# The last stage's residual rows and gate rows are loaded into buffers of the experts stage

**Profile.** The page is one execution under the profiler, slowest core; times in us unless marked ns, Lnnn a source line. Parts: engine busy times, 40 slices in busy tenths (PEclk is TensorE's granted clock), DMA queues, the critical chain, the costliest instruction groups (busy, mean ns, idle before and its releaser), DMA issues. The chain is left out here.

```text
span 3234.5 us, 53278 instructions
## 1 busy us (share of the span) xinstructions
PE 2813.3 (87%) x20047; PEld 2495.5 (77%) x20047; DVE 1841.6 (57%) x3831; ACT 1206.3 (37%) x2126; POOL 759.5 (23%) x1203
## 2 busy tenths in 40 slices
PE   6999999878999687869983399999999999999970
PEld 2888788656777576758872399999999999999970
DVE  6666433235555688834546656666666666666635
ACT  3522133213555444323330244444444444444422
POOL 4243000016554446710010001111111111111111
PEclk8999999988999898979985599999999999999995
DMA  7377622438886313143322445555555555555528
GB/s 294 91 244 223 202 89 96 161 89 196 190 197 135 114 42 102 50 139 116 107 112 85 158 157 184 184 183 183 183 183 183 183 183 183 183 183 183 183 54 344
DMA packets 325567, 514.01 MB, mean 159 GB/s; under 512 B 57818, under 2 KB 215650, under 8 KB 323842
## 3 DMA queue, kind: packets, MB, share of 16 engines
q1 hardware_dynamic: 293042, 410.18, 40.1%
q0 software_dynamic: 20256, 67.65, 7.8%
q10 hardware_dynamic: 12096, 33.94, 2.8%
HBM read 404.96 MB, written 122.52 MB: 163 GB/s over the span
## 5 line engine op out<-in xcount | busy, mean ns | idle before, releaser
L2698 DVE TENSOR_TENSOR ex_wlow<-ex_w,ex_whigh 128x2048 fp32r<-128x2048 f32 x192 | 440.1, 2292 | 159.3 <-ACT ex_whigh L2638 159.1
L2638 ACT ACTIVATE ex_whigh<-ex_w 128x2048 fp32r<-128x2048 f32 x192 | 367.0, 1912 | 253.2 <-DMA ex_w<-in_w_up 141.5
L2518 POOL DMA_INDIRECT ff_rows<-ex_YR,ex_sel_out x32 | 82.3, 2572 | 1079.6 <-DVE ex_YC L2690 1074.8
L2526 PE MATMUL ex_Y<-ex_hs_high,ex_whigh 128*128 128x272 f32 x1024 | 302.3, 295 | 17.1 <-DVE ex_hs_low L2714 17.1
L2526 PE MATMUL ex_G<-ex_xs_high,ex_whigh 128*128 128x272 f32 x1024 | 301.1, 294 | 2.3 <-DVE ex_xs_low L2682 2.3
L2528 PE MATMUL ex_G<-ex_xs_high,ex_wlow 128*128 128x272 f32 x1024 | 297.4, 290 | 0.0
L2526 PE MATMUL ex_U<-ex_xs_high,ex_whigh 128*128 128x272 f32 x1024 | 296.9, 290 | 0.0
L2528 PE MATMUL ex_U<-ex_xs_high,ex_wlow 128*128 128x272 f32 x1024 | 296.6, 290 | 0.0
L2528 PE MATMUL ex_Y<-ex_hs_high,ex_wlow 128*128 128x272 f32 x1024 | 296.5, 290 | 0.0
L2527 PE MATMUL ex_G<-ex_xs_low,ex_whigh 128*128 128x272 f32 x1024 | 295.3, 288 | 0.0
L2527 PE MATMUL ex_U<-ex_xs_low,ex_whigh 128*128 128x272 f32 x1024 | 294.9, 288 | 0.0
(11 more groups left out here) (386 smaller groups left out, 7335.8 us busy)
## 6 DMA issues: line engine op xcount, KB each, us to landing
ex_w<-in_w_gate SPq DMA_DIRECT2D x64, 1024.0 KB, 5.3
ex_w<-in_w_up SPq DMA_DIRECT2D x64, 1024.0 KB, 7.7
ex_w<-in_w_down SPq DMA_DIRECT2D x64, 1024.0 KB, 7.0
hg_rows<-hg_pool_rows SPq DMA_DIRECT2D x68, 256.0 KB, 2.9
hp_w<-in_ada_w SPq DMA_DIRECT2D x64, 256.0 KB, 3.7
at_k_high<-key_parts SPq DMA_DIRECT2D x64, 256.0 KB, 4.2
hg_pool_rows<-hp_res ACTq DMA_DIRECT2D x34, 384.0 KB, 2.5
hp_w<-in_w_in SPq DMA_DIRECT2D x48, 256.0 KB, 3.1
```

What stands on the lines that cost most here:

```text
L2518: pool.indirect_dma_start(ff_d, bass.IndirectOffsetOnAxis(ap=sel_out[0:n, i:i + 1], axis=0), src, None, compute_op=ALU.add).then_inc(s_sc, 16)
L2526: nc.tensor.matmul(out, wh, xh, start=start, stop=False)
L2638: nc.scalar.activation(h, v, ACT.Copy).then_inc(s_high, 1)
L2698: nc.vector.tensor_tensor(l, v, h, ALU.subtract).then_inc(s_low, 1)
```

**Starting point.**

| what | before |
|---|---|
| time, median of 3 | 3240.25 us (3238.38 to 3246.21) |
| profiled execution: its time, its span | 3236.21 us, 3234.5 us |
| PE, DVE, ACT, POOL busy in the span | 2813.3, 1841.6, 1206.3, 759.5 us |
| first transfer of `finish` issued | 3159.37 us |
| last store issued | 3230.98 us |

**Computes.**

```python
def rms_norm(x, g):
    xf = x.astype(jnp.float32)
    y = xf * lax.rsqrt(jnp.mean(jnp.square(xf), axis=-1, keepdims=True) + EPS)
    return (y * g.astype(jnp.float32)).astype(x.dtype)
...
        ff = _expert_choice_ffn(u, w_router[l], w_gate[l], w_up[l], w_down[l])
        x = x + g2 * rms_norm(ff, norm_post_ffn[l])
        return x, k, v, s_f, s_b
```

**Patch.** The gate rows get a buffer of their own in `experts`. Behind the last weight load SyncE loads them, and then, as each weight buffer has been split for the last time, four tiles of the residual into it, and two more into the buffer of gathered rows: 14 of 17 tiles. `finish` no longer opens buffers of its own: it runs inside the scope of `experts`, and takes `ff` tiles into dead high parts of the weights, the three remaining residual tiles (one transfer, behind the `ff` load of tile 4) into dead low parts, and results into dead result buffers. An `ff` buffer is reused after the multiplication instead of after the addition. ScalarE issues the store of a tile after the square of the tile two ahead, instead of one ahead. Clearing of semaphores and a barrier between the two stages are gone.

```diff
--- before.py
+++ after.py
...
-def experts(nc, g, a, xn_d, ff_d):
+def experts(nc, g, a, gates, x1_d, xn_d, ff_d, out):
...
         W = m.sb("ex_w", [P, LOADS, 4 * KD * P])
+        G2 = m.sb("ex_gate", [P, 2, D])
...
+        s_x1, s_g2 = [sem(f"x1_{i}") for i in range(LOADS + 1)], sem("g2")
...
+                def x1_tiles(dst, t, n, done):
+                    sp.dma_start(dst, x1_d[t * P:(t + n) * P, :].rearrange("(t p) d -> p t d", p=P)).then_inc(done, 16)
+
                 over_experts(sp, body)
+                sp.dma_start(G2[:, :, :], gates[1].partition_broadcast(P)).then_inc(s_g2, 16)
+                for i in range(LOADS):
+                    sp.wait_ge(s_low, UNITS * (E_N - 1) + 2 * (CHUNKS - LOADS + i) + 2)
+                    x1_tiles(W[:, i, :].rearrange("p (t d) -> p t d", d=D), 4 * i, 4, s_x1[i])
+                sp.wait_ge(s_tx, KD * E_N)
+                x1_tiles(XG[:, :, :], 4 * LOADS, 2, s_x1[LOADS])
...
+        def x1_early(t):
+            return W[:, t // 4, (t % 4) * D:(t % 4 + 1) * D] if t < 4 * LOADS else XG[:, t - 4 * LOADS, :]
+
+        finish(nc, x1_d, ff_d, out, m, G2, s_g2, x1_early, s_x1, WH, WL, YR, yT, xs)
+
+
+def finish(nc, x1_d, ff_d, out, m, G2, s_g2, x1_early, s_x1, WH, WL, YR, yT, xs):
+
+    R, EARLY = 4, 14
+    rows_in = lambda buffer, i, n: buffer[:, i:i + n, :].rearrange("p u (t d) -> p (u t) d", d=D).bitcast(F32)
+    ff, x1_late = rows_in(WH, 0, 2), rows_in(WL, 0, 2)
+    sums = yT[:, :, :].rearrange("p d c -> p (d c)")
+    y = [YR[:, 0, :], YR[:, 1, :], sums[:, 0:D], sums[:, D:2 * D]]
+    sq = xs[:, :, :].rearrange("p k c -> p (k c)")[:, 0:D]
+    st, mh = m.sb("fi_stats", [P, TILES]), m.sb("fi_mh", [P, 1])
+    sem = lambda x: m.sem("fi_" + x)
+    s_mh, s_q, s_c, s_r, s_t, s_y, s_late = map(sem, ("mh", "q", "c", "r", "t", "y", "late"))
+    s_in, s_o = [sem(f"in{i}") for i in range(R)], [sem(f"o{i}") for i in range(R)]
+
+    def y_rows(t):
+        return out["y_sample"][0, t * P:(t + 1) * P, :] if t < LAT_TILES else out["y_prompt"][0]
+
+    with nc.Block() as block:
+        @block.sync
+        def _(sp):
+            for t in range(TILES):
+                if t >= R:
+                    sp.wait_ge(s_t, t - R + 1)
+                sp.dma_start(ff[:, t % R, :], ff_d[t * P:(t + 1) * P, :]).then_inc(s_in[t % R], 16)
+                if t == R:
+                    sp.dma_start(x1_late[:, 0:TILES - EARLY, :],
+                                 x1_d[EARLY * P:TILES * P, :].rearrange("(t p) d -> p t d", p=P)).then_inc(s_late, 16)
+
+        @block.gpsimd
+        def _(pool):
+            nc.gpsimd.memset(mh[:, :], -0.5).then_inc(s_mh, 1)
+            pool.wait_ge(s_mh, 1)
+            for t in range(TILES):
+                v = st[:, t:t + 1]
+                pool.wait_ge(s_q, t + 1)
+                nc.gpsimd.tensor_scalar(v, v, 1.0 / D, EPS, ALU.mult, ALU.add).then_inc(s_c, 1)
+                pool.wait_ge(s_c, t + 1)
+                nc.gpsimd.tensor_tensor(v, v, mh[:, :], ALU.pow).then_inc(s_r, 1)
+
+        @block.scalar
+        def _(act):
+            for t in range(TILES + 2):
+                if t < TILES:
+                    act.wait_ge(s_in[t % R], 16 * (t // R + 1))
                     if t >= 1:
...
+                        act.wait_ge(s_q, t)
+                    nc.scalar.activation(sq, ff[:, t % R, :], ACT.Square, accum_out=st[:, t:t + 1]).then_inc(s_q, 1)
+                if t >= 2:
+                    act.wait_ge(s_y, t - 1)
+                    act.dma_start(y_rows(t - 2), y[(t - 2) % R]).then_inc(s_o[(t - 2) % R], 16)
+            for b in range(R):
+                act.wait_ge(s_o[b], 16 * ((TILES + R - 1 - b) // R))
+
+        @block.vector
+        def _(dve):
+            dve.wait_ge(s_g2, 16)
+            for t in range(TILES):
+                b = t % R
+                dve.wait_ge(s_r, t + 1)
+                if t >= R:
+                    dve.wait_ge(s_o[b], 16 * (t // R))
+                nc.vector.scalar_tensor_tensor(out=y[b], in0=ff[:, b, :], scalar=st[:, t:t + 1],
+                                               in1=G2[:, LAT if t < LAT_TILES else CTX, :], op0=ALU.mult, op1=ALU.mult).then_inc(s_t, 1)
+                if t < EARLY:
+                    dve.wait_ge(s_x1[t // 4], 16)
+                    x1 = x1_early(t)
+                else:
+                    dve.wait_ge(s_late, 16)
+                    x1 = x1_late[:, t - EARLY, :]
+                dve.wait_ge(s_t, t + 1)
+                nc.vector.tensor_tensor(y[b], y[b], x1, ALU.add).then_inc(s_y, 1)
```

More of the change, by code:

```diff
@@ L2732, in _ @@
                 over_experts(dve, body)
[L2735 to L2779, removed]
-                    if t >= 1:
[L2781 to L2797, removed]
@@ L2839, in program @@
         choose(nc, g, ff_d)
-        experts(nc, g, a, xn_d, ff_d)
-        finish(nc, g, gates, x1_d, ff_d, out)
+        experts(nc, g, a, gates, x1_d, xn_d, ff_d, out)
 _INS = ['x_prompt', 'x_sample', 'cache_na_k', 'cache_na_v', 'state_hgrn', 'c', 'c_ctx', 'ada_w', 'ada_b',
```

**Forecast.** Transfers were taken to bound the last stage, with VectorE becoming the other limit: 5.4 + 44.2 + 3.5 = 53 us instead of 75, less 3 us put back, about 19 us gained. Forecast 3221 us, in 8 of 10 cases 3215 to 3229.

**After the run.** New time over old: 0.995, so faster.

| what | before | after |
|---|---|---|
| time, median of 7 | 3240.25 us | 3223.29 us (3217.42 to 3234.59) |
| profiled execution: its time, its span | 3236.21, 3234.5 us | 3222.87, 3221.2 us |
| last stage: first issue, end of the span | 3159.37, 3234.5 us | 3160.60, 3221.2 us |
| length of the last stage | 75.1 us | 60.6 us |
| moved in the last stage | 27.82 MB | 19.43 MB |

The kernel became faster: the ratio is 0.995, with an interval of 0.9934 to 0.9966, which is 11 to 21 us. The last stage became 14.5 us shorter. Executions of one kernel spread over 14 us before and 17 us after, and the last stage began between 3156.5 and 3166.0 us in the six profiles of this study.

A forecast was written before the change was run, and what follows sets the result against it.

The forecast's parts named there:

- The 19 us: Whole kernel: expected gain, from a last stage 22 us shorter with 3 us put back.
- That the early loads cost nothing ahead of the stage: Tail of the last expert: 8.4 MB load on resting queues in about 20 us, before the scatter, adding nothing.
- that VectorE becomes the other limit, at 2.6 us a tile: Last stage: VectorE's 1.28 + 1.23 us and small gaps make 2.6 us a tile, 44.2 us for 17 tiles.
- The sum: Last stage: 5.4 us to VectorE's first instruction, 44.2 us of tiles, 3.5 us last store; 53 us instead of 75.
- the 56 us forecast: Last stage: its expected length, 53 us with 3 us put back.
- That the late residual load and the later stores give back some 3 us: Last stage: 1.57 MB queued ahead of tiles 5 and later, stores behind later squares, transfers at about 96%; 3 us lost.
- The rival named in the prediction,: Last stage: four feed-forward buffers and later stores leave queues unfilled; 3.75 us a tile, 73 us, no change; same 0.07.
- That the dropped barrier is worth under 1 us: Between the last two stages: removing the barrier gains under 1 us.

**Why the prediction was right, and which step of it failed.**

**The main cause.** The change made the kernel faster because it moves 8.4 MB out of a last stage that transfers bound. Before, that stage moved 27.8 MB at up to 419 GB/s and took 75.1 us; after, 19.4 MB and 60.6 us. With the residual and gate loads alone put back into the stage, in the changed kernel, it took 73.6 us, and the whole 3238.68 us, a ratio of 1.0005 to the kernel before. With the loads kept early, but the old order of stores and of buffer reuse, the stage took 64.6 us: the loads give 10.5 of the 14.5 us without the new orders, the orders 4.0 us on top of them, and all that the change does besides the loads is worth 1.5 us in the stage when the loads are not moved.

The prediction had this mechanism and the direction: faster, by about 19 us, to 3221 us; measured were 17 us, to 3223.29 us, with an interval of 11 to 21 us. That the number came so close is in part luck. The 19 us were to come from the last stage, and the stage gave 14.5; the two profiled executions lie 13.3 us apart, and against the median of 25 further executions of the kernel before, 3237.69 us, the gain is 14.4 us.

**That the early loads cost nothing ahead of the stage** (argued from idle queues in the last expert) held for the transfers: they were through by 3130 us, the trace shows 1 GB/s from there to 3143 us, and the scatter was issued at 3143 us. From the first scatter of the last expert but one to the first scatter of the last, the kernel before took 59.9 us, and so did two of the four kernels with early loads (the one without GpSimd's scale and the one with the old orders). The other two, the changed kernel among them, took 61.4 us; in these TensorE's granted clock fell to 0.50 for some 3 us on the way. Whether the early loads have a part in that 1.5 us is open: neither of the two kernels without early loads shows it, but with six profiles that can be chance.

**The step that failed: that VectorE becomes the other limit, at 2.6 us a tile.** The sum was 5.4 us to the first multiplication, 44.2 us for 17 tiles and 3.5 us for the last store, 53 us, and 3 us on top. Measured were 5.9, 50.9 and 3.8 us, 60.6 us in all, so the term that was too small is that of the tiles. It left out GpSimd, which makes each tile's scale with two instructions on 128 numbers. In the kernel before they were cheap, because VectorE rested for a third of the time (10.0 of 15 us busy). In the costliest groups of the last stage (busy us, mean ns of one) the kernel before has

```profile
L2770 POOL TENSOR_TENSOR fi_stats<-fi_stats,fi_mh 128x1 f32<-128x1 f32 x17 | 11.1, 651 | 1.4
L2768 POOL TENSOR_SCALAR fi_stats<-fi_stats 128x1 f32<-128x1 f32 x17 | 4.3, 250 | 52.2 <-ACT fi_sq L2779 52.2
```

and the kernel after has

```profile
L2788 POOL TENSOR_TENSOR fi_stats<-fi_stats,fi_mh 128x1 f32<-128x1 f32 x17 | 22.6, 1327 | 1.4
...
L2786 POOL TENSOR_SCALAR fi_stats<-fi_stats 128x1 f32<-128x1 f32 x17 | 16.4, 967 | 13.6 <-ACT ex_xs L2797 12.8
```

The same 34 instructions take 39.0 us instead of 15.4. Single ones show why: one that starts behind an instruction of VectorE ends when that ends, or 0.40 us behind it (1.29 and 1.60 us), where one that meets a resting VectorE takes 0.19 and 0.55 us. VectorE's own durations did not change. The scale of the next tile then comes so late that VectorE rests 0.44 us behind its addition, and tiles follow each other every 3.04 to 3.06 us in 10 of 16 cases. Of the other six, three come every 2.52 to 2.53 us, where GpSimd had got ahead and its scale was ready before the addition ended.

The trace of the kernel before held the warning, and the 2.6 us stood in none of its rows: no two multiplications there are less than 2.98 us apart. Its second to fourth tiles came at distances of 2.98 to 3.26 us, each behind a wait of VectorE for GpSimd. The first two rows here are the scale and the multiplication of the third tile; the last is the same instruction of GpSimd beside a resting VectorE:

```profile
3173.67 1.53 POOL L2770 TENSOR_TENSOR fi_stats<-fi_stats,fi_mh 128x1 f32<-128x1 f32 x1
...
3175.23 1.28 DVE L2794 SCALAR_TENSOR_TENSOR fi_y<-fi_ff,fi_stats,fi_gate 128x1024 f32<-128x1024 f32 x1 [0.44 <-POOL fi_stats L2770]
...
3181.87 0.54 POOL L2770 TENSOR_TENSOR fi_stats<-fi_stats,fi_mh 128x1 f32<-128x1 f32 x1
```

The Trainium skill, page "SBUF — State Buffer", section "SBUF: two separate sides", states that VectorE and GpSimd share a pair of ports which an instruction of VectorE with two SBUF inputs can hold against one of GpSimd that reads SBUF, that the one which starts first has it for its whole instruction, and that it "is an exclusive lock, not a bandwidth split". The trace agrees where VectorE is first: GpSimd's first instruction takes 1.29 us instead of 0.19, and VectorE's keeps its 1.28 us. It fits the other way round, too: where GpSimd's second instruction began first, it took 0.54 us, and VectorE's addition began 0.37 us later than elsewhere, though 0.20 us ahead of the end that the trace has for GpSimd's. This stands once each in the changed kernel, in the one without the late residual load and in the one with the old orders.

That GpSimd's part is a cost was measured: without its two instructions the stage took 54.1 us, 6.5 us less than the changed kernel's. Of the 6.5 us, 1.2 lie ahead of the first multiplication and 5.2 in the distances (43.0 instead of 48.2 us). Some 0.9 us of the 1.2 would be there beside a resting VectorE too (0.19 and 0.55 us and the gaps around them). So the sum of 53 us was close for the engines that it named, and GpSimd's part is more than the 4.5 us by which the stage exceeded the 56 us forecast.

**That the late residual load and the later stores give back some 3 us** was half right. The late load, 1.57 MB ahead of tile 5, does make a wait: the distances there are 3.93 and 3.33 us. But without that load the stage was only 1.0 us shorter, because 13 of 16 distances then stood at 2.98 to 3.06 us, GpSimd's pace. And no cost of the later store shows: with the old order of stores and of buffer reuse, and the loads kept early, the stage took 64.6 us, 4.0 us more. Together the two new orders gain; the store's order by itself was not run.

**The rival named in the prediction,** that queues would drain and a tile stay at 3.75 us (about 3238 us in all), did not come: the distances average 3.0 us. Transfers did rest, for a fifth of the time late in the stage, but what held them back there was the 3.05 us, not the number of buffers: without GpSimd's instructions, with the same four buffers, 419 GB/s moved from 3180 to 3200 us.

**That the dropped barrier is worth under 1 us** stood without a row, and holds. It lies ahead of the stage's first issue: from the start of the last scatter instruction to that issue the kernel before took 14.3 us, and the five kernels without the barrier 13.6 to 13.7 us, which is 0.6 to 0.8 us less.

**What to carry to other kernels.**

Loads whose data is long ready belong into buffers that die early, in a stage whose queues rest: here they landed before the next stage's own traffic, and in two of four profiles they added nothing to the 59.9 us ahead of it. When a bound is lifted, recost every engine in the chain of a tile under the new overlap, not at its old mean: the mean of GpSimd's first instruction went from 0.25 to 0.97 us when VectorE stopped resting. Here a small instruction of GpSimd that met VectorE at work lasted as long as VectorE's instruction beside it, and it cost time wherever the next tile's scale was not ready ahead. So such scales are candidates for another engine; that was not tried here.

**What the runs showed of the hardware that was not expected.**

Behind the last scatter GpSimd's sequencer drains for 7.9 us at the end of the experts' block (7902 ns in all six profiles), while no transfer moves: 0 GB/s from 3150.7 to 3158.6 us before the change. The first issue of the last stage comes behind it in each of them, and the change leaves it as it was.

In the changed kernel TensorE's granted clock fell to 0.50 (1.2 GHz) at about 3113 us, after a wait of 1.8 us for VectorE, and was at 1.00 (2.4 GHz) again by 3117 us; the steps of the last expert, 0.5 us later than in the kernel before up to there, were 2.0 us later behind it.

```profile
3113.00:3114.00 1.00, 1.00 (x6) 1.00 (x6) 1.00 (x1) 0.00 (x0) 0.00 (x0) 0.50 0.00 0
```

The kernel before has the same wait, and stayed at 1.00, as did the kernel with the loads put back. Of the three other kernels with early loads one, that without the late residual load, shows the dip and two don't, so no cause of it is settled.
